# Sums over partitions in a two-block mixer kernel: one 128-column product or four 32-column products

## The chip, the cores and the metric

The kernel runs on one core of one Trainium2 chip. The metric is the device time of one execution in microseconds (us). TensorE (PE) is traced on two tracks: PE shows matmuls, PEld shows the weight loads that go before them. VectorE is DVE, ScalarE is ACT, GpSimd is POOL, SyncE is SP. Several of PE's matmuls are in flight at a time, so their drawn durations (200 to 600 ns) overlap; what counts for time is the distance from one start to the next.

## What is computed

Two transformer-like blocks run one after the other on 512 tokens of width 1024, in float32. The first has adaptive norms, a short convolution beside a two-direction RWKV scan, and a convolutional FFN; the second has an HGRN2 scan beside sliding-window attention, and a gated FFN. What the change touches are the places where a sum over 128 partitions is wanted for a vector or two:

```
mod = silu(c) @ ada_w + ada_b                       # rows turned into columns, 4 or 2 partial rows summed
kk  = kk * rsqrt(max(sum(kk * kk, over a head), 1e-24))
var = mean(square(y - mu), over a head)             # group norm after the RWKV scan
rms_norm(x) = x * rsqrt(mean(x * x) + eps) * g      # token norms ahead of and behind both FFNs
o_hg = rmsnorm(o_hg, hg_norm_w)                     # per head of HGRN2
```

## The kernel before, in words

Activations lie with features on the 128 partitions and tokens along the free axis. A sum over features for 128 tokens is a product on PE: the 128x128 block of squares is the stationary operand (the weights), a column of ones (or two columns that pick a head each, or a quarter of the partitions) is the moving operand, and the result is a column or two for 128 tokens in PSUM. Each such float32 product stands in the trace as two weight loads and two matmuls, which are called two records below; a product of the large stages uses float32r operands and is one record. The program on each engine is an order written out by hand; engines wait for each other on semaphores, and each engine runs its own list strictly in that order.

The order on PE, with the places of such sums (line numbers are those of the kernel before):

- token norms (L610), then the adaptive rows of slots g = 0 to 7: `ada_rows` (L592, four column groups of 32 with `tile_position=(0, 32*q)`) and after each the sums of the slot before it, `ada_sums` (L600, 2 products for each g, 16 in all). ACT copies the rows out of PSUM between the two (L1471); DVE forms `mod` at the end (L2107). Their weights come in four DMAs (L541); slots 6 and 7 come in the last two.
- `W_IN` and its parts, the input projection: `split_product` (L647). `head_sums` (L705, 24 products) stands in it ahead of the last step; ACT and DVE prepare split weights (L1403, L2091).
- gates and transposes, then the scan: 12 chunks in two directions, all as 64x64 tiles (L780, L886 to L927). For eight of the steps there are the second adaptive rows (L967, 32 weight columns on four column groups), and `ada_select` (L978, 4 products each, 32 in all) between the third `dx` and the next `turned`.
- the norm of the RWKV output: means (L1047), gate (L1049), `headpair` sums of squares (L1054, 16 products), roots spread back (L1061), then DVE's L2354 to L2361.
- `W_OUT`, then `blocks_summed` (L617, 4 products of the accumulated squares in `sum_rest`, 4 of the last block in `sum_last`), root, `UP1`, `DOWN1`, again sums (L617, L1082, L1083), `W_IN2` and its interleaved HGRN2 and attention work. The low levels of HGRN2 (L1113 and L1126) are float32 products with 32 weight columns on the four column groups and 32 moving columns, 64 products in one burst.
- `output_sums` (L1215, 16 products), attention, `W_OUT2`, `UP2` with sums beside its first tile (L617, 8 products), `DOWN2`, sums (L617, 8 products), final norm.

Of the kernel before, what the change touches and what calls it, by code (L numbers as in the profile page):

```python
# [14 lines left out]
P = 128  # L15
D = 1024
KB = D // P
# [17 lines left out]
HC = 128  # L35
NH = 4
NB = TX // HC
# [133 lines left out]
def two_blocks(nc, xT, ctxT, vec, con, band, w8, w11, lora, gup, outT):  # L171
    with ExitStack() as ctx:
# [3 lines left out]
        s = {}  # L176
# [5 lines left out]
        banks = [ctx.enter_context(nc.psum_tensor(f"bank{b}", [P, 512], F32)) for b in range(8)]  # L182
# [98 lines left out]
        ident, ones, headones = kcol("ident"), kcol("ones"), kcol("headones")  # L281
        select = kcol("sel", 2, 2)
        quarters = kcol("sums")
        headpair = headones[:, ::HD]
# [6 lines left out]
        hf_b = Area(at_h + KB * TX).take(KB, TX)  # L291
        sq_out2 = Area(0).take(KB, TX)
        acc_out = Area(40100).take(TX)
        acc_down = [Area(at_mix + c * TX).take(TX) for c in range(2)]
# [15 lines left out]
        ada_row = Area(2 * KB * P).take(4, 4 * P)  # L310
        gates = Area(staged).take(2, 2, NC, NJ, L)
        at_scan = staged + 4 * NC * NJ * L
        kk_sq = Area(9 * TT + 4 * TX).take(NJ, TT)
# [6 lines left out]
        ada_row2 = xa.take(2, P)  # L320
# [33 lines left out]
        yst, yc, ysq, y_free, y_free2, y_free3, y_rwkv = (A3.take(4, TX) for _ in range(7))  # L354
# [32 lines left out]
        og, sqg = vv, Area(at_z + NHB * HC).take(4, TX)  # L387
# [101 lines left out]
        sums_b = [banks[2][:, 0:1], banks[3][:, 0:1], banks[0][:, 0:1], banks[2][:, 1:2]]  # L489
# [8 lines left out]
        def _(sp):  # L498
# [12 lines left out]
            def load_stage(name, src, at, begun=0):  # L511

                g = SLOT[name]
                _, n, per = next(st for st in STAGES if st[0] == name)
                for u in range(begun, min(2, n)):
                    load(g + u, 0, src, at + u, FREED[g + u - 2] if g > FIRST else None)
                if n > 3:
                    with sp.Fori(1, n // 2) as i:
                        for u in range(2):
                            by, n0 = FREED[g + u]  # L520
                            step = FREED[g + u + 2][1] - n0
                            load(g + u, i, src, at + u, (by, n0 - step + step * i))
                if n > 2 and n % 2:
                    load(g, n // 2, src, at, FREED[g + n - 3])
# [60 lines left out]
        def _(pe):  # L585
            mm = nc.tensor.matmul

            def ada_rows(w, out):

                for k in range(2):  # L590
                    for q in range(4):
                        last = mm(out[32 * q:32 * q + 32, :].rearrange("r (c m) -> r c m", c=2), siluc[:, 2 * q + k, :],  # L592
                                  w[:, :, 2 * q + k, :], start=k == 0, stop=k == 1, tile_position=(0, 32 * q))
                last.then_inc(s["product"], 1)

            def ada_sums(g):

                pe.wait_ge(s["ada_row"], g + 1)
                for m in range(2 * g, 2 * g + 2):
                    last = mm(banks[3][:, 2 * m:2 * m + 2], ada_row[:, m // 4, P * (m % 4):P * (m % 4) + P], quarters,  # L600
                              start=True, stop=True)
                return last

            norms = [0]
# [9 lines left out]
            def blocks_summed(sums, src, first, last):  # L614

                for b, to in enumerate(sums):
                    ins = mm(to, src[:, P * b:P * b + P], ones[:, 0:1], start=first, stop=last)  # L617
                return ins

            def sum_rest(acc, count):  # L620
# [78 lines left out]
            def head_sums():  # L699

                pe.wait_ge(s["head_sq"], NJ)
                pe.wait_ge(s["taken"], 27)
                for j in range(NJ):
                    for b in range(TT // P):
                        last = mm(banks[7][:, 8 * b + 2 * j:8 * b + 2 * j + 2], kk_sq[:, j, P * b:P * b + P], headpair,  # L705
                                  start=True, stop=True)
                last.then_inc(s["head_sum"], 1)

            def ffn_up(name, used, normed, beside=()):
# [45 lines left out]
            for g in range(8):  # L755
                if g in (0, 3, 6):
                    pe.wait_ge(s[f"ada_in{g // 3}"], 16 if g < 6 else 32)
                ada_rows(ada_w[g], banks[4 + g % 4][:, 0:2 * P])
                if g > 0:
                    ada_sums(g - 1)  # L760
# [10 lines left out]
            def done(name, d, count):  # L771

                if count > 0:
                    pe.wait_ge(s[f"{name}{d}"], count)
# [197 lines left out]
            def ada_select(n):  # L972

                pe.wait_ge(s["ada_row"], 8 + n + 2)
                done("nr", 1, n + 2)
                for u in range(2):
                    for c in range(2):
                        last = mm(banks[4][:, 4 * u + 2 * c:4 * u + 2 * c + 2], ada_row2[:, u, :], select[:, c, :],  # L978
                                  start=True, stop=True)
                last.then_inc(s["ada_turned"], 1)  # L980

            both = (0, 1)
            for n in range(-2, NC):
                m, q = n + 1, n + 2
# [26 lines left out]
                if ada:  # L1011
                    ada_select(n)
# [35 lines left out]
            for j in range(NJ):  # L1048
                mm(banks[4 + j][:, :], gup_sb[:, j * P:(j + 1) * P], g_lo, start=True,  # L1049
                   stop=True).then_inc(s["gate_mm"], 1)  # L1050
            for j in range(NJ):
                pe.wait_ge(s["head_sq"], NJ + j + 1)
                for b in range(4):
                    last = mm(banks[0][:, 8 * b + 2 * j:8 * b + 2 * j + 2], ysq[:, j, P * b:P * b + P], headpair,  # L1054
                              start=True, stop=True)
            last.then_inc(s["head_sum"], 1)
            pe.wait_ge(s["head_root"], 2)
            for j in range(NJ):
                for b in range(4):
                    for e, r in enumerate(HALVES):  # L1060
                        last = mm(banks[j][r, P * b:P * b + P], yst[:, b, j, e:e + 1].broadcast_to([P, HD]), ident,  # L1061
                                  start=True, stop=True)
# [16 lines left out]
            pe.wait_ge(s["squares"], 5 * KB)  # L1079
            blocks_summed(sums_b[0:3], hf_b[:, KB - 1, :], False, True)  # L1080
            last_block = slice(TX - P, TX)
            mm(sums_b[3], acc_down[1][:, last_block], ones[:, 0:1], start=True, stop=False)  # L1082
            mm(sums_b[3], hf_b[:, KB - 1, last_block], ones[:, 0:1], start=False,  # L1083
               stop=True).then_inc(s["square_sum"], 1)
            pe.wait_ge(s["root"], 4)
            root_spread(banks[4], 4)
            root_spread(banks[5], 0)
# [121 lines left out]
            def output_sums():  # L1209

                pe.wait_ge(s["head_sq"], 2 * NJ + NH)
                pe.wait_ge(s["h_o"], NH)
                for hd in range(NH):
                    for n in range(NB):
                        last = mm(banks[2][:, NB * hd + n:NB * hd + n + 1], sqg[:, hd, HC * n:HC * n + HC], ones[:, 0:1],  # L1215
                                  start=True, stop=True)
                last.then_inc(s["head_sum"], 1)

            def roots_spread(hd):
# [1604 lines left out]
```

## Time and profile before

| | us |
|---|---|
| median of 3 runs | 1660.35 (1658.63 to 1661.67) |
| span of the profiled execution | 1657.6 |
| PE busy / PEld busy in it | 1571.5 / 1324.2 |
| DVE / ACT / POOL busy in it | 885.0 / 572.7 / 219.5 |
| mean granted TensorE clock, share of full speed | 0.962 |

The span runs from the first to the last instruction of the profiled execution; the timed runs come out 2.75 us above it at the median. PE is in use in 95% of the span, so the first question for each edit is whether PE's list is what the end waits for at that place.

### The profile page before, as it was taken

The numbers are of one execution on the slowest core, as the hardware profiler recorded it, in microseconds if no ns is written. First come the engines' busy times: TensorE is split into PE (matmuls) and PEld (weight loads), VectorE is DVE, ScalarE is ACT, GpSimd is POOL, SyncE is SP. The second block draws the span as 40 slices with busy tenths as digits, with TensorE's granted clock in tenths as the row PEclk, the third lists the DMA queues.
The fourth block names the chain that finished last, engine by engine and source line by source line (L and its number), as shares of the span: only waits on it lengthen the run. The fifth ranks groups of instructions, "written<-read, shape, count | busy, mean of one in ns | idle before, by whom it ended". The sixth has DMA issues, their size and how long they took to land.

```text
span 1657.6 us, 36556 instructions
## 1 busy us (share of the span) xinstructions
PE 1571.5 (95%) x15540; PEld 1324.2 (80%) x15540; DVE 885.0 (53%) x1417; ACT 572.7 (35%) x987; POOL 219.5 (13%) x230
## 2 busy tenths in 40 slices
PE   7899998999999978999999999999979999999997
PEld 3787886999999766778777887777867788888886
DVE  1624213665566445888887224667454556555222
ACT  3422334332232223434443223535544222323221
POOL 0000002333233010111111121000001011111111
PEclk8899997999999988999999998999979999999999
DMA  8242100332210121222222232221102222222221
GB/s 340 77 147 77 51 26 8 99 106 92 81 42 4 53 77 52 98 79 102 101 81 107 88 104 76 82 79 57 46 26 98 80 93 86 100 101 95 90 102 68
DMA packets 38750, 139.74 MB, mean 84 GB/s; under 512 B 3040, under 2 KB 3552, under 8 KB 38112
## 3 DMA queue, kind: packets, MB, share of 16 engines
q1 hardware_dynamic: 38480, 135.76, 23.4%
q8 instruction: 104, 1.70, 0.4%
q10 hardware_dynamic: 144, 2.10, 0.3%
q14 instruction: 22, 0.18, 0.0%
HBM read 135.75 MB, written 2.10 MB: 83 GB/s over the span
## 4 chain that ended last, share of the span: by engine, by line
PE 86%; DVE 8%; ACT 3%; issue 1%; DMA 0%; POOL 0%; DVEq 0%; SPq 0%; ACTq 0%
PE bank L647 58%; PE bank L780 12%; DVE ffn_sb L2471 2%; PE bank L657 2%; PE bank L967 1%; PE bank L610 1%; PE bank L886 1%; PE bank L908 1%; PE bank L888 1%; PE bank L592 1%; PE bank L1285 1%; PE bank L910 1%; ACT arena L1752 1%; DVE w_in L2091 1%; PE bank L1256 1%
## 5 line engine op out<-in xcount | busy, mean ns | idle before, releaser
L647 PE MATMUL bank<-hf_hi,w_up 128*128 128x512 f32 x1376 | 424.9, 390 | 0.0
L647 PEld LDWEIGHTS bank<-hf_hi,w_up 128*128 128x128 f32 x1376 | 259.1, 188 | 53.6
L647 PE MATMUL bank<-hf_lo,w_up 128*128 128x512 f32 x688 | 271.2, 394 | 4.8 <-DVE w_up L2091 4.3
L647 PE MATMUL bank<-act_hi,w_down 128*128 128x512 f32 x704 | 216.8, 389 | 0.0
L780 PE MATMUL bank<-arena 64*64 64x32 f32 (+2 forms) x4992 | 177.0, 227 | 8.5 <-POOL arena L1930 7.6
L780 PEld LDWEIGHTS bank<-arena 64*64 64x64 f32 x4992 | 170.6, 137 | 13.2 <-issue 8.7
L1403 ACT ACTIVATE w_up<-ring 128x1024 fp32r<-128x1024 f32 x88 | 93.0, 1058 | 215.9 <-PE bank L647 215.9
L2091 DVE TENSOR_TENSOR w_up<-ring,w_up 128x1024 fp32r<-128x1024 f32 x88 | 108.0, 1229 | 105.3 <-ACT w_up L1403 105.2
L647 PEld LDWEIGHTS bank<-hf_lo,w_up 128*128 128x128 f32 x688 | 129.5, 188 | 39.4 <-DVE w_up L2091 13.2
L2471 DVE SCALAR_TENSOR_TENSOR ffn_sb<-ffn_sb 128x512 f32<-128x512 f32 x176 | 151.5, 861 | 5.5
L647 PEld LDWEIGHTS bank<-act_hi,w_down 128*128 128x128 f32 x704 | 132.2, 188 | 27.4
L647 PE MATMUL bank<-act_lo,w_down 128*128 128x512 f32 x352 | 137.1, 389 | 1.3 <-DVE w_down L2097 1.3
L2091 DVE TENSOR_TENSOR w_in<-ring,w_in 128x1024 fp32r<-128x1024 f32 x48 | 58.5, 1223 | 139.9 <-ACT w_in L1403 139.7
L1988 POOL TENSOR_TENSOR act_lo<-ffn_sb,act_hi 128x512 f32 x44 | 72.9, 1656 | 443.5 <-ACT act_hi L1681 429.8
L647 PE MATMUL bank<-hx_hi,w_in 128*128 128x512 f32 x384 | 120.4, 395 | 0.0
L647 PE MATMUL bank<-h_hi,w_in 128*128 128x512 f32 x320 | 98.8, 390 | 0.0
L2097 DVE TENSOR_TENSOR w_down<-ring,w_down 128x1408 fp32r<-128x1408 f32 x32 | 52.1, 1628 | 86.8 <-ACT w_down L1420 86.8
L1403 ACT ACTIVATE w_in<-ring 128x1024 fp32r<-128x1024 f32 x48 | 50.4, 1055 | 138.9 <-PE bank L647 130.9
L1420 ACT ACTIVATE w_down<-ring 128x1408 fp32r<-128x1408 f32 x32 | 44.2, 1381 | 155.6 <-PE bank L647 155.6
L647 PEld LDWEIGHTS bank<-hx_hi,w_in 128*128 128x128 f32 x384 | 73.7, 192 | 15.3
L647 PE MATMUL bank<-hx_lo,w_in 128*128 128x512 f32 x192 | 76.7, 400 | 5.4 <-ACT arena L1478 3.6
L647 PEld LDWEIGHTS bank<-act_lo,w_down 128*128 128x128 f32 x352 | 66.1, 188 | 15.4 <-DVE w_down L2097 1.8
(319 smaller groups left out, 2364.8 us busy)
## 6 DMA issues: line engine op xcount, KB each, us to landing
ring<-w SPq DMA_DIRECT2D x76, 1024.0 KB, 4.7
ring<-w SPq DMA_DIRECT2D x32, 704.0 KB, 4.0
ring<-w SPq DMA_DIRECT2D x64, 256.0 KB, 2.9
arena<-w SPq DMA_DIRECT2D x2, 3072.0 KB, 22.6
x<-xT SPq DMA_DIRECT2D x1, 2048.0 KB, 11.8
arena<-w SPq DMA_DIRECT2D x2, 1024.0 KB, 20.3
x<-xT ACTq DMA_DIRECT2D x1, 2048.0 KB, 8.9
outT<-x SPq DMA_DIRECT2D x4, 512.0 KB, 2.7
```

The lines of the kernel that those rows point to most:

```text
L592: last = mm(out[32 * q:32 * q + 32, :].rearrange("r (c m) -> r c m", c=2), siluc[:, 2 * q + k, :], w[:, :, 2 * q + k, :], start=k == 0, st ...
L610: last = mm(bank[:, 0:t], ones, sq[:, k, :], start=k == 0, stop=k == KB - 1)
L647: ins = mm(out, w[:, a, k, :], of_block(b, k0 + k), start=first and k == 0 and m == 0, stop=last and k == n - 1 and m == 2)
L657: ins = mm(out, w[:, a, k, :], of_block(b, k), start=k == 0 and m == 0, stop=k == KB - 1 and m == 2)
L780: last = mm(out(j, r), lhs(j, r), rhs(j, r), start=True, stop=True)
L886: mm(out[r], sc.ktrt[r, n % 3, j, 0:L], sc.S[r, n % 2, j, :], start=True, stop=False)
L1403: act_f(w[:, 0], slot_view(g)[:, at:at + blocks, :], ACT.Copy).then_inc(s["w_hi"], 1)
L1420: act_f(w_down[half][:, 0], slot_view(g, HALF), ACT.Copy).then_inc(s["w_hi"], 1)
L1988: nc.gpsimd.tensor_tensor(act_lo[:, bass.ds(j, 1), :].rearrange("p a t -> p (a t)"), silu[u], act_hi[:, bass.ds(j, 1), :].rearrange("p a t ...
L2091: V.tensor_tensor(w[:, 1], slot_view(SLOT[name] + u)[:, c * KB:c * KB + KB, :], w[:, 0], ALU.subtract).then_inc(s["w_lo"], 1)
L2097: V.tensor_tensor(w[:, 1], slot_view(SLOT[name] + half, HALF), w[:, 0], ALU.subtract).then_inc(s["w_lo"], 1)
L2471: ins = V.scalar_tensor_tensor(to, pad[u][:, n // 3:n // 3 + GRID_H, n % 3:n % 3 + GRID_W], tap_w[u][:, n:n + 1], to, ALU.mult, ALU.add)
```

## The change

Every sum with one or two moving columns is issued by a helper, `narrow`, as four products: each takes 32 of the 128 weight columns, writes 32 of the 128 PSUM partitions, and is put on its own column group by `tile_position=(0, c)`. The results are the same numbers in the same places. The semaphores and the place of each sum in PE's order are the same. The moving operand is read four times instead of once.

```diff
+            def narrow(out, w, moving, **flags):
+
+                for c in range(0, P, 32):
+                    last = mm(out[c:c + 32], w[:, c:c + 32], moving, tile_position=(0, c), **flags)
+                return last
...
             def ada_sums(g):
-                    last = mm(banks[3][:, 2 * m:2 * m + 2], ada_row[:, m // 4, P * (m % 4):P * (m % 4) + P], quarters,
+                    last = narrow(banks[3][:, 2 * m:2 * m + 2], ada_row[:, m // 4, P * (m % 4):P * (m % 4) + P], quarters,
...
             def blocks_summed(sums, src, first, last):
-                    ins = mm(to, src[:, P * b:P * b + P], ones[:, 0:1], start=first, stop=last)
+                    ins = narrow(to, src[:, P * b:P * b + P], ones[:, 0:1], start=first, stop=last)
```

In the same way `mm` becomes `narrow` in `head_sums` (L705), in `ada_select` (L978), for the `headpair` sums of `ysq` (L1054), for the two products of the last token block (L1082, L1083) and in `output_sums` (L1215). All in all these are 144 products: 16 + 24 + 32 + 16 + 40 + 16.

## Rows read from the trace of the kernel before

**Rows 1.** The page's chain that ended last: its shares by engine.
```profile
PE 86%; DVE 8%; ACT 3%; issue 1%; DMA 0%; POOL 0%; DVEq 0%; SPq 0%; ACTq 0%
```
**Rows 2.** PE groups by line: busy us, mean ns, then idle before them.
```profile
L1126 PE MATMUL bank<-arena 128*32 128x32 f32 x640 | 6.9, 198 | 2.8 <-issue 2.8
```
**Rows 3.** Timeline 1080 to 1083 us: start, us, engine, line; a burst on column groups.
```profile
1080.11 0.61 PE L647 MATMUL bank<-h_hi,w_in 128*128 128x512 f32 x2
...
1080.66 1.30 PE L1113 MATMUL bank<-arena 128*32 128x32 f32 x128
...
1082.22 0.63 PE L647 MATMUL bank<-h_hi,w_in 128*128 128x512 f32 x2
```
**Rows 4.** Timeline, the two halves of a later burst of the same kind.
```profile
1089.39 0.80 PE L1126 MATMUL bank<-arena 128*32 128x32 f32 x68
...
1091.61 0.72 PE L1126 MATMUL bank<-arena 128*32 128x32 f32 x60 [1.43 <-issue]
```
**Rows 5.** The same chain in order of time, 38 to 46 us: start, us, what.
```profile
38.24 0.94 PE bank L600 x4
39.19 1.86 PE bank L592 x16
...
43.86 1.81 PE bank L600 x8
```
**Rows 6.** Issue and landing of the last two row DMAs, and DVE's split weights.
```profile
L541 SPq DMA_DIRECT2D arena<-w x2: 472/1460/2447, 15.2 to 17.7; - x2
...
DMA to landing us min/median/max: 19.9/20.3/20.7
...
42.48 2.36 DVE L2091 TENSOR_TENSOR w_in<-ring,w_in 128x1024 fp32r<-128x1024 f32 x2 [15.98 <-ACT w_in L1403]
```
**Rows 7.** Chain 205 to 235 us, around `head_sums`.
```profile
209.24 6.92 PE bank L705 x48
216.16 18.34 PE bank L647 x96
```
**Rows 8.** Windows: stretch, then busy us per engine, granted clock (PEclk), DMA.
```profile
212.00:213.00 1.00, 1.00 (x9) 1.00 (x9) 0.00 (x0) 0.00 (x0) 0.00 (x0) 0.77 0.58 74
...
219.00:220.00 1.00, 1.00 (x5) 0.78 (x5) 0.00 (x0) 0.00 (x0) 0.00 (x0) 0.82 0.00 0
```
**Rows 9.** Chain in one scan chunk, 420 to 430 us.
```profile
421.09 1.88 PE bank L967 x64
...
427.76 0.98 PE bank L978 x8
```
**Rows 10.** Timeline 454 to 456 us: DVE's last transpose, the end of `turned`.
```profile
454.01 0.45 DVE L2228 STREAM_TRANSPOSE arena<-arena 128x256 f32<-128x256 f32 x1
...
455.28 0.20 PEld L923 LDWEIGHTS bank<-arena 64*64 64x64 f32 x4
```
**Rows 11.** Chain 565 to 574 us, norm of the RWKV output.
```profile
567.45 3.48 PE bank L1054 x32
...
571.85 2.00 PE bank L1061 x16
```
**Rows 12.** Chain at three places where sums end behind another wait.
```profile
637.28 1.99 ACT w_up L1403 x2
...
1019.36 1.89 ACT w_in L1403 x2
...
1196.93 5.01 PE bank L1215 x32
...
1203.21 0.39 ACT arena L1789
```
**Rows 13.** Timeline 1200 us: what ACT does while `output_sums` runs.
```profile
1200.71 2.19 ACT L1882 ACTIVATE arena<-arena 128x512 f32<-128x512 f32 x4
```
**Rows 14.** Chain at the sums beside UP2 and behind DOWN2; ACT's table load there.
```profile
1285.92 1.68 PE bank L617 x16
...
1646.03 1.07 PE bank L617 x8
...
1646.00 1.28 ACT L1397 ACT_TABLE_LOAD   x1
```

More of the change, by code:

```diff
@@ L599, in ada_sums @@
                 for m in range(2 * g, 2 * g + 2):
-                    last = mm(banks[3][:, 2 * m:2 * m + 2], ada_row[:, m // 4, P * (m % 4):P * (m % 4) + P], quarters,
-                              start=True, stop=True)
+                    last = narrow(banks[3][:, 2 * m:2 * m + 2], ada_row[:, m // 4, P * (m % 4):P * (m % 4) + P], quarters,
+                                  start=True, stop=True)
                 return last
@@ L704, in head_sums @@
                     for b in range(TT // P):
-                        last = mm(banks[7][:, 8 * b + 2 * j:8 * b + 2 * j + 2], kk_sq[:, j, P * b:P * b + P], headpair,
-                                  start=True, stop=True)
+                        last = narrow(banks[7][:, 8 * b + 2 * j:8 * b + 2 * j + 2], kk_sq[:, j, P * b:P * b + P], headpair,
+                                      start=True, stop=True)
                 last.then_inc(s["head_sum"], 1)
@@ L977, in ada_select @@
                     for c in range(2):
-                        last = mm(banks[4][:, 4 * u + 2 * c:4 * u + 2 * c + 2], ada_row2[:, u, :], select[:, c, :],
-                                  start=True, stop=True)
+                        last = narrow(banks[4][:, 4 * u + 2 * c:4 * u + 2 * c + 2], ada_row2[:, u, :], select[:, c, :],
+                                      start=True, stop=True)
                 last.then_inc(s["ada_turned"], 1)
@@ L1053, in _ @@
                 for b in range(4):
-                    last = mm(banks[0][:, 8 * b + 2 * j:8 * b + 2 * j + 2], ysq[:, j, P * b:P * b + P], headpair,
-                              start=True, stop=True)
+                    last = narrow(banks[0][:, 8 * b + 2 * j:8 * b + 2 * j + 2], ysq[:, j, P * b:P * b + P], headpair,
+                                  start=True, stop=True)
             last.then_inc(s["head_sum"], 1)
@@ L1081, in _ @@
             last_block = slice(TX - P, TX)
-            mm(sums_b[3], acc_down[1][:, last_block], ones[:, 0:1], start=True, stop=False)
-            mm(sums_b[3], hf_b[:, KB - 1, last_block], ones[:, 0:1], start=False,
-               stop=True).then_inc(s["square_sum"], 1)
+            narrow(sums_b[3], acc_down[1][:, last_block], ones[:, 0:1], start=True, stop=False)
+            narrow(sums_b[3], hf_b[:, KB - 1, last_block], ones[:, 0:1], start=False,
+                   stop=True).then_inc(s["square_sum"], 1)
             pe.wait_ge(s["root"], 4)
@@ L1214, in output_sums @@
                     for n in range(NB):
-                        last = mm(banks[2][:, NB * hd + n:NB * hd + n + 1], sqg[:, hd, HC * n:HC * n + HC], ones[:, 0:1],
-                                  start=True, stop=True)
+                        last = narrow(banks[2][:, NB * hd + n:NB * hd + n + 1], sqg[:, hd, HC * n:HC * n + HC], ones[:, 0:1],
+                                      start=True, stop=True)
                 last.then_inc(s["head_sum"], 1)
```

## The prediction, as it stood before the result

> **What bounds the kernel now.** I read the page's chain first: 86% of what ended last is PE's own work [rows 1], so PE time is worth time unless a local wait says otherwise. Then I read the groups by line for idle time ahead of the sums and of bursts like the new ones, the timeline around each of them for the start-to-start distances, the chain in order of time at each site to see whether the sum or something else is late, and the windows for the clock.
>
> A sum has one or two moving columns, yet its records cannot start closer than its weights load. Sixteen L617 records take 1.68 us in the chain [rows 14] (105 ns each), eight L978 records 0.98 us [rows 9], 32 L1054 records 3.48 us [rows 11] (109 ns). So a sum of two records costs about 0.21 us at full clock, and the 128 weight columns, not the moving columns, set that. In `head_sums` 48 records take 6.92 us [rows 7], 144 ns each, because the granted clock falls from 1.0 to 0.5 (2.4 to 1.2 GHz) inside it [rows 8].
>
> **The price of the new form.** Each sum becomes four products on four column groups, eight records. The trace holds a near twin: L1113 is float32, 32 weight columns on the same four groups, each product again two records, only with 32 moving columns in place of one or two. Its 128 records are drawn over 1.30 us [rows 3]; without the last matmul's tail they take about 1.23 us, 9.6 ns each. The big products around it give the whole cost of the insertion: the second of the pair that starts at 1080.11 would be done two steps of 0.227 us later, at 1080.56, and the second L647 record after the burst starts at 1082.22, so the first was at 1081.99. That is 1.43 us for 128 records: 1.23 us plus 0.20 us for leaving and re-entering the full-width form. The bounds for one record are these. Below: nothing shows less than 9.6 ns; fewer moving columns might give a little, I take none. Above: L967, also 32 weight columns on four groups but 128 moving columns, takes 29 ns (1.88 us for 64) [rows 9]. I take 9.6 ns, since the moving side shrinks rather than grows. A sum then costs 8 x 9.6 = 77 ns instead of 213 ns, and a place where the form changes costs 0.20 us.
>
> The Trainium skill, TensorE: Matmul & The Clock Gate, "Wait — 56ns, not 53.3ns?", says starts never come closer than about 25 ns however few columns move. By that, eight records would cost an estimated 200 ns and the change would give nothing. The L1113 row speaks against it here; it is the page's side of rival B.
>
> **Site by site**, gains at the end of the program:
>
> 1. `ada_sums` (L600). PE runs there at half clock (16 records of rows with 256 columns take 1.86 us), and the chain alternates 0.94 us of sums with 1.86 us of rows [rows 5]. Rows and sums now share one form. Even at twice 9.6 ns, 16 records are 0.31 us, so PE gains 0.6 us for each slot. It cannot keep this: slots 6 and 7 need DMAs that were issued by 17.7 us and land up to 20.7 us later, at 38.4 [rows 6], and the rows of slot 6 now start at 39.19, so 0.7 us are left ahead of them. Behind them, `mod` on DVE stands after two split-weight steps that end at 44.84 [rows 6], while PE ends its sums at 45.67 [rows 5]; another 0.8 us. Sum 1.5 us; bounds 0.8 (if slot 6 gains nothing) and 2.5.
> 2. `head_sums` (L705). 24 sums are 192 records, 1.85 us, and 0.1 us of form change on each side. From 209.24 the next L647 would start at about 211.2 instead of 216.16: 4.95 us. Its weights are there, since PE runs straight on today. Then the clock: it is at 0.5 between a window that shows 0.77 and one that shows 0.82 [rows 8], that is from 212.54 (46% of that microsecond at half) to 219.36; the part behind the sums, 216.16 to 219.36 at half speed, costs 1.6 us. The sparse stretch shrinks to 2 us. A stretch of L617 sums of 1.68 us [rows 14] is followed by full-speed products, so I expect no fall and take the 1.6 us too: 6.5 us. Bounds 4.0 (the fall comes anyway) and 6.6.
> 3. `ada_select` (L978), eight times. The chain in the chunk has only PE in it and 0.98 us for eight records [rows 9]. New: 32 records, 0.31 us, and a form change that the old one had as well (its 0.98 us is 0.86 us of loads and 0.12 us more); I keep 0.18 us, so 0.49 us. Next late would be DVE's transposes for the fourth `nx`, which comes behind `turned`: the last of them ends at 454.46, `turned` ends at 455.28 [rows 10], so 0.49 us earlier is still after them, in early chunks too, where `results` do not come between. 8 x 0.49 = 3.9 us; bounds 2.0 (DVE catches half) and 4.5.
> 4. `ysq` sums (L1054). 128 records, 1.23 us, plus 0.2: 1.43 instead of 3.48 us [rows 11], 2.0 us. Nothing else is late: the root steps of DVE and ACT follow directly. Behind them 16 L1061 records take 2.00 us at half clock until DVE can begin [rows 11]; they may come before the fall now, which would give up to 1.0. I take half of that, 0.5. Bounds 1.5 and 3.1.
> 5. Sums ahead of UP1, behind DOWN1 and in `output_sums` (L1215). No gain. Ahead of UP1 and behind DOWN1 the root waits in ACT's list behind two split-weight steps of 1.9 to 2.0 us [rows 12]. `output_sums` shrinks from 5.01 us [rows 12] by 3.5 us, but the next scores wait for ACT's L1789 [rows 12], which stands behind four L1882 activations that end at 1202.9 [rows 13] whatever PE does. If ACT's cover were gone it would be worth 0.5, 0.5 and up to 3.5 us.
> 6. Sums beside UP2 (L617). 16 records of 1.68 us [rows 14] plus about 0.1 become 64 records, 0.61 us, plus 0.2: 0.95 us. The spread root, its copy and DVE's split weights follow PE, so it is kept: 0.9.
> 7. Sums behind DOWN2. Eight of 1.07 us [rows 14] become 32, some 0.5 us with tail. ACT's table load ends at 1647.28 [rows 14], shortly after the earlier reciprocal would be ready, so 0.4.
>
> **Instruction supply** is the cost on the other side. The change adds 144 x 3 products, each two loads and two matmuls: 1728 instructions. The trace shows what happens when a long run of short ones goes fast: the second L1126 burst stops after 68 records for 1.43 us, released by nothing but issue [rows 4]. L1113 and the five bursts of L1126 are six of 128 records; two of them stop, for 2.8 us together [rows 2]. New bursts on the path are 192 (L705) and 128 records (L1054); the others are 16 to 64. By 2 in 6 for each 128 records that is 0.5 + 0.33, or 0.8 stops, and I charge one: 1.4 us. Bounds 0 and 4.2 (three). The Trainium skill, Runtime: NRT & Kernel Launch, "Instruction fetch mechanics", says that instructions come in blocks of 256, so an estimate is 7 more blocks, and that fetch is hidden because dispatch is slower than the refill; the stop in the row shows that it is not hidden in this form.
>
> **The sum.** 1.5 + 6.5 + 3.9 + 2.5 + 0.9 + 0.4 = 15.7, less 1.4 = 14.3 us. The profiled execution of 1657.6 us would become 1643.3; the median stands 2.75 us above the span, so 1646.0.
>
> **The rivals.**
>
> A. The forecast: gain between 11 and 17 us. Chance 0.77.
>
> B. The column groups bring no overlap for one or two moving columns; each record takes about the 29 ns of L967 [rows 9] instead of 9.6. The change breaks even at 107 / 4 = 27 ns per record, and decides the other way above it. A sum would cost 235 ns against 213; with 104 sums on the path (24, 32, 16, 16, 8, 8) that is +2.3 us, and form changes at `head_sums`, L1054 and UP2 add 0.6; the supply adds nothing at that pace. Result about 1663, slower by 0.17%; at 35 ns a sum costs 280 ns and the result is about 1668, slower by 0.5%. For it: the only such row in the scan has this pace. Against: L967's pace is what its 128 moving columns take, and L1113 shows that with 32 it drops to a third. Chance 0.04 that it ends slower by over 0.2%, 0.04 that it ends within it. The 25 ns of the Trainium skill, TensorE: Matmul & The Clock Gate, would land in the second of these.
>
> C. The records are fast, but what is won comes back. The clock still falls around 212 us (item 2 loses 1.6 and pays some of the last W_INC products at half speed), three stops come, the scan gives half, `ada_sums` gives 0.8: 15.7 - 2.5 - 1.9 - 0.7 - 4.2 = 6.4 us, result 1654. For it: both stops and a fall are in the trace before. Against: they would all have to come together. Chance 0.11.
>
> D. More than the sum: no stop, L1061 at full speed, half of the largest part of item 5 through: 15.7 + 0.5 + 1.7 = about 18, result 1642. Chance 0.04.
>
> **How the numbers follow.** A measurement of this kernel can tell about 0.2% (3.3 us) from no change. Faster by more than that: A, C and D, 0.92. Same: 0.04. Slower: 0.04. The likeliest gives 1646.0. The range has to take in the bounds of the terms and most of C: 1641 to 1653.
>
> **What the profile would show.** L705, L1054, L1215 and L978 groups with four times the records; in the chain 1.9 to 2.0 us for L705 (step 2 right), or 5 us and more (rival B); granted clock 1.0 throughout 205 to 225 us (the 1.6 us right); 0.5 us for each L978 group; `output_sums` short with PE then idle on ACT's L1789 (item 5 right); PE idle released by issue inside L705 or L1054 (supply). The prediction is wrong if records of one moving column do not start about 10 ns apart, if the clock falls at other places because PE's list is sparser, or if DVE rather than PE is late in the scan.

## The result, and the profile after

The changed kernel takes 1647.7 us in the median (1642.0 to 1651.0, 4 runs); the kernel before took 1660.9 beside it. The ratio is 0.9926 with a 95% interval of 0.9901 to 0.9951. Twice more beside the kernel before, with more runs each, it came to 0.9948 (0.9927 to 0.9969) and 0.9957 (0.9940 to 0.9975). The mean of the three, 0.9944, is 9.3 us. So the change makes the kernel faster and the time fell into the forecast range, but the gain is nearer to 9 than to the 14.3 us forecast; that the first set, of 4 runs, came nearer to it (12.3 us by its ratio) than the two later ones is luck. The profiled execution agrees: its span is 1648.1 us, 9.5 us below that of before.

In the changed kernel every line number behind the helper is 6 higher (L647 is L653, L967 is L973, L1061 is L1067). The sums of all sites are now issued by one line, L591 in `narrow`, so they are told apart by place.

The page of the changed kernel: first its chain by engine, which answers to [rows 1], then the instruction queue (packets, MB, share). The kernel before had 104 such packets, 1.70 MB.

```profile
PE 86%; DVE 7%; ACT 3%; DMA 1%; issue 1%; SPq 1%; POOL 0%; DVEq 0%; ACTq 0%
...
q8 instruction: 110, 1.80, 0.5%
```

"issue" is 1% of the chain in both kernels; DMA and SPq are at 1% where they had 0%, and DVE has lost 1%.

PE's groups by line and shape (busy us, mean ns | idle before and its releaser), changed kernel:

```profile
L591 PE MATMUL bank<-k_,arena 128*32 128x2 f32 x448 | 5.9, 176 | 4.6 <-ACT arena L1477 4.2 <-issue 0.4
L591 PE MATMUL bank<-k_,arena 128*32 128x1 f32 x352 | 4.0, 172 | 0.2 <-ACT arena L1715 0.2
L591 PE MATMUL bank<-k_,x 128*32 128x2 f32 x256 | 3.6, 174 | 0.3 <-issue 0.3
```

The third group is `ada_select` in the scan: 8 chunks of 32 records.

The chain in order of time (start us, us, what), changed kernel, around `head_sums`, for [rows 7]:

```profile
206.83 1.28 PE bank L591 x97
208.11 0.39 issue
208.49 0.61 PE bank L591 x49
209.10 16.91 PE bank L653 x96
```

2.27 us from the first sum to the next paired product, where it was 6.92; and the 96 products behind it take 16.91 instead of 18.34 us, because the granted clock stays at 1.0 from 204 to 222 us (in [rows 8] it stood at 0.5). Here is the timeline of the same place:

```profile
206.76 1.35 PE L591 MATMUL bank<-k_,arena 128*32 128x2 f32 x141
208.49 0.61 PE L591 MATMUL bank<-k_,arena 128*32 128x2 f32 x51 [0.39 <-issue]
```

141 records are drawn over 1.35 us, 9.6 ns each: the price that [rows 3] gave. That still holds the last record's own 0.17 us; from start to start they are 8.4 ns apart.

The chain at `ada_sums` and what stands behind it, for [rows 5] and [rows 6]:

```profile
17.94 19.20 DMA arena<-w
37.15 0.04 issue
37.19 1.98 PE bank L598 x16
39.17 0.02 issue
39.19 0.02 ACT arena L1477
...
39.47 1.06 ACT w_in L1409
40.53 0.02 issue
40.55 2.36 DVE w_in L2097 x2
...
45.76 4.59 PE bank L663 x10
```

PE is no longer the chain here; the row DMA is, and then ACT and DVE.

The chain at the `ysq` sums, for [rows 11]:

```profile
561.21 1.22 PE bank L591 x91
...
563.34 1.12 PE bank L1067 x16
```

3.48 became 1.22 us, and the spread of the root behind it takes 1.12 instead of 2.00 us, at full clock now.

Beside UP2, and behind DOWN2 at the very end, for [rows 14]:

```profile
1275.31 0.64 PE bank L591 x58
1275.95 5.67 PE bank L653 x24
...
1636.03 1.28 ACT L1403
...
1637.59 2.09 PE bank L639 x8
```

Where the 9.5 us of this pair of profiles arose is read from the start of the same instruction in both, as after less before: first L657 (now L663) −2.9; start of `head_sums` −2.3; first paired product behind it −7.0; end of W_INC −8.5; first product of the scan −8.5; first head mean behind the scan (L1047, 560.34, now L1053, 554.10) **−6.2**; behind the `ysq` stage −9.4; UP1 −9.2; DOWN1 −8.9; behind `output_sums` −9.0; first product behind the sums beside UP2 −11.6; sums behind DOWN2 −10.0; end −9.5. Every site gave about what it should, but for the scan: it was to give 3.9 us and took 2.3.

What is new in the scan is idle time that only "issue" ends. PE groups of the changed kernel between 262 and 556 us:

```profile
L786 PE MATMUL bank<-arena 64*64 64x32 f32 (+2 forms) x4992 | 178.5, 226 | 10.6 <-POOL arena L1936 7.6 <-issue 2.4 <-DVE arena L2220 0.5
L894 PE MATMUL bank<-x,arena 64*64 64x64 f32 x384 | 23.4, 218 | 0.9 <-issue 0.9
L931 PE MATMUL bank<-arena,x 64*64 64x64 f32 x256 | 19.3, 218 | 0.7 <-issue 0.7
```

The kernel before, between 282 and 556 us (its own wait of 7.6 us for POOL lies ahead of this window, so that one is not new):

```profile
L780 PE MATMUL bank<-arena 64*64 64x32 f32 (+2 forms) x4864 | 170.1, 225 | 0.9 <-DVE arena L2214 0.5 <-issue 0.4
```

The chain of the changed kernel in one chunk shows both, the select's records and the stops (16 and 13 of the 32 records are in the chain):

```profile
304.35 0.24 PE bank L591 x16
304.59 0.27 issue
304.85 0.31 PE bank L591 x13
305.16 7.42 PE bank L786 x236
312.58 0.73 issue
313.31 1.71 PE bank L786 x52
```

### The profile page after: what moved, and what is told of

Same layout as the page of the kernel before. It is cut to its first block, busy times and chain, and to the rows that moved or that the text cites. A ratio compares the mean times of both kernels' runs of the same rounds, so it can differ in the third digit from the quotient of the medians.

```text
span 1648.1 us, 38284 instructions
## 1 busy us (share of the span) xinstructions
PE 1542.5 (94%) x16404; PEld 1295.0 (79%) x16404; DVE 884.6 (54%) x1417; ACT 572.5 (35%) x987; POOL 219.5 (13%) x230
## 4 chain that ended last, share of the span: by engine, by line
PE 86%; DVE 7%; ACT 3%; DMA 1%; issue 1%; SPq 1%; POOL 0%; DVEq 0%; ACTq 0%
PE bank L653 61%; PE bank L786 12%; PE bank L663 2%; DMA arena<-w 1%; PE bank L973 1%; DVE ffn_sb L2477 1%; PE bank L914 1%; DVE w_in L2097 1%; PE bank L892 1%; SPq L509 1%; PE bank L894 1%; PE bank L1291 1%; PE bank L916 1%; ACT arena L1758 1%; PE bank L806 1%
## 5 line engine op out<-in xcount | busy, mean ns | idle before, releaser
L653 PE MATMUL bank<-hf_hi,w_up 128*128 128x512 f32 x1376 | 426.1, 391 | 0.0
L653 PEld LDWEIGHTS bank<-hf_hi,w_up 128*128 128x128 f32 x1376 | 259.9, 189 | 53.9
L653 PE MATMUL bank<-hf_lo,w_up 128*128 128x512 f32 x688 | 272.0, 395 | 4.3 <-DVE w_up L2097 4.3
L653 PE MATMUL bank<-act_hi,w_down 128*128 128x512 f32 x704 | 216.9, 389 | 0.0
L786 PE MATMUL bank<-arena 64*64 64x32 f32 (+2 forms) x4992 | 178.5, 226 | 10.6 <-POOL arena L1936 7.6
L1409 ACT ACTIVATE w_up<-ring 128x1024 fp32r<-128x1024 f32 x88 | 93.0, 1058 | 217.5 <-PE bank L653 217.5
L653 PEld LDWEIGHTS bank<-hf_lo,w_up 128*128 128x128 f32 x688 | 129.9, 189 | 39.6 <-DVE w_up L2097 13.0
L653 PEld LDWEIGHTS bank<-act_hi,w_down 128*128 128x128 f32 x704 | 132.1, 188 | 27.7
L653 PE MATMUL bank<-act_lo,w_down 128*128 128x512 f32 x352 | 137.1, 389 | 1.4 <-DVE w_down L2103 1.4
L653 PE MATMUL bank<-hx_hi,w_in 128*128 128x512 f32 x384 | 119.7, 393 | 0.0
L1409 ACT ACTIVATE w_in<-ring 128x1024 fp32r<-128x1024 f32 x48 | 50.4, 1055 | 139.5 <-PE bank L653 131.0
L653 PE MATMUL bank<-h_hi,w_in 128*128 128x512 f32 x320 | 98.8, 390 | 0.0
L653 PEld LDWEIGHTS bank<-hx_hi,w_in 128*128 128x128 f32 x384 | 72.8, 190 | 15.0
L653 PE MATMUL bank<-hx_lo,w_in 128*128 128x512 f32 x192 | 75.8, 395 | 5.4 <-ACT arena L1484 3.6
L1936 POOL TENSOR_TENSOR arena<-arena 128x256 f32<-128x256 f32 x88 | 60.1, 708 | 135.4 <-ACT arena L1571 100.8
```

The costliest lines, as they stand in the source:

```text
L653: ins = mm(out, w[:, a, k, :], of_block(b, k0 + k), start=first and k == 0 and m == 0, stop=last and k == n - 1 and m == 2)
L786: last = mm(out(j, r), lhs(j, r), rhs(j, r), start=True, stop=True)
L1409: act_f(w[:, 0], slot_view(g)[:, at:at + blocks, :], ACT.Copy).then_inc(s["w_hi"], 1)
L1936: nc.gpsimd.tensor_tensor(to, a, b, ALU.mult).then_inc(s[f"{name}{d}"], 1)
```

## The theories

**S (supply).** PE's instructions arrive in packets that come no closer than some 3.5 us (supposed here; the second set measures it). Wherever PE's list is used up faster than that, PE stops or slows. The scan's own work, thousands of records of about 30 ns, is near this pace already, so 48 more instructions in each chunk (16 become 64) cost about what the short form saves.

**L (luck).** The stops and the granted clock differ from one execution to the next; the scan's missing 6 us are of that kind.

## First set: the scan

`e1_after_again` is the changed kernel, unchanged.

> The changed kernel once more, beside the three that follow, as their yardstick. Theory S (supply): PE gets its instructions in blocks that come no closer than about 3.5 us; the scan ran at that pace already, so the 48 instructions that each ada_select gained cost about what its shorter weight loads saved. Then this is again near 1648 us, and the stretch from the first L973 to the start of L1053 is 277 to 280 us (277.4 before, 279.7 in the changed kernel's profile). Theory L (luck): the profiled execution was a slow one, and the scan normally gains the 3.9 us of the prediction. Then the stretch is about 273.5 us and the median about 1646.

Measured: 1649.9 us (1644.0 to 1658.2, 12 runs), ratio 0.9948 (0.9927 to 0.9969). The scan takes 276.8 us, just under what S gave and 3.3 above what L gave. In `e2_scan_wide` the select has its wide form back, all else is as changed:

```diff
-                        last = narrow(banks[4][:, 4 * u + 2 * c:4 * u + 2 * c + 2], ada_row2[:, u, :], select[:, c, :],
+                        last = mm(banks[4][:, 4 * u + 2 * c:4 * u + 2 * c + 2], ada_row2[:, u, :], select[:, c, :],
```

> The changed kernel with ada_select as before, four products of 128 weight columns; all else narrow. Theory S: the scan stretch is 277.4 us as before, and the time is the same as or up to 2.3 us less than that of the changed kernel (1645.5 to 1648), with a smaller spread between executions. Theory L: 3.9 us more than the changed kernel, about 1651.5.

Measured: 1649.5 us (1642.5 to 1653.2, 9 runs), ratio 0.9933 (0.9912 to 0.9955). By the ratios that is 2.5 us less than `e1_after_again`, give or take 5 us by the two intervals; the 3.9 us more of theory L lie outside. `e3_scan_merged` issues the select wide, but with both column pairs of `select` moved at once, so that there are two products in a chunk where there were four (and sixteen in the changed kernel):

```diff
-                    for c in range(2):
-                        last = narrow(banks[4][:, 4 * u + 2 * c:4 * u + 2 * c + 2], ada_row2[:, u, :], select[:, c, :],
-                                      start=True, stop=True)
+                    last = mm(banks[4][:, 4 * u:4 * u + 4], ada_row2[:, u, :], select.rearrange("p b q -> p (b q)"),
+                              start=True, stop=True)
```

> The changed kernel with ada_select as two products of 128 weight columns and four moving columns (the two selections side by side): per step 4 records and 8 instructions, instead of 8 and 16 before and 32 and 64 in the changed kernel. Loads save 0.43 us a step on any theory. Theory S: this keeps it, 8 x 0.43 = 3.4 us less than with four wide products, and some more from 8 instructions fewer: scan stretch 273 to 274 us, time 1642 to 1644. Theory L: about the changed kernel's own best, 0.5 us above it, about 1646.5.

Measured: 1641.7 us (1638.8 to 1647.3, 6 runs), ratio 0.9909 (0.9882 to 0.9936), just below what S gave and 5 us below what L gave. `e4_scan_only` is the kernel before with the short form in the select alone.

> The kernel before with ada_select alone narrow. Theory S: no gain, 1660.9 to 1663. Theory L: 3.9 us less than before, about 1657.

Measured: 1657.9 us (1651.1 to 1665.5, 12 runs), ratio 0.9987 (0.9967 to 1.0006); the 3.9 us of step 3 would have been 0.9976. The middle, a gain of 2.2 us, lies between the theories, and the interval holds both 3.9 us and no gain, so the times alone do not decide; the length of the scan does. It is given below for all kernels of the study.

## Second set: the parts alone, and the supply by itself

`f1_head_only` is the kernel before with `narrow` in `head_sums` alone.

> The kernel before with one edit: head_sums alone uses the form of four products. Forecast's step 2: head_sums takes 1.9 to 2.3 us instead of 6.92, no fall of the granted clock around it, together 6.5 us less: a median near 1653 when the kernel before shows 1659.5. The rival (the clock falls by its own account, whatever the sums are): in the second profile of the changed kernel the clock stood at 0.5 from 213.5 to 216.7 us although the sums had ended before 213; then the gain is 4.9 us plus or minus 1.6, near 1654.5. The profile tells them apart better than the times: the granted clock between 205 and 222 us, and the distance from the last product before head_sums to the first paired product behind W_INC.

Measured: 1652.8 us (1648.4 to 1658.3, 11 runs), ratio 0.9960 (0.9941 to 0.9979), 6.6 us by the ratio. Its interval, 3.5 to 9.8 us, holds the rival's 4.9 as well; what tells them apart in this profile is the clock. The chain:

```profile
209.80 1.71 PE bank L591 x123
211.51 8.56 PE bank L653 x48
```

Without a stop this time, 6.92 us are 1.71, and the granted clock is 1.0 in all windows from 204 to 222 us.

`f2_rest_only` is the changed kernel with `head_sums` and `ada_select` back in the wide form.

> The changed kernel with head_sums and ada_select back in the wide form, so the four-product form is left in ada_sums, the sums of ysq, beside UP1, DOWN1, UP2, DOWN2 and in output_sums. Forecast's steps 1, 4, 6, 7: 1.5 + 2.5 + 0.9 + 0.4 = 5.3 us less than before, near 1654. If the split of the work is right, this gain and that of head_sums alone add up to the gain of the kernel with the merged select less 2.4 us (17.8 - 2.4 = 15 by its medians), or to that of the changed kernel (9.5 to 10). A rival: the row DMAs' landing (37.1 to 38.6 us in the profiles so far) takes most of step 1, and clock falls elsewhere the rest: 3 us, near 1656.5.

Measured: 1653.4 us (1648.7 to 1659.9, 12 runs), ratio 0.9958 (0.9937 to 0.9979): 7.0 us by the ratio against 5.3 expected, and the rival's 3 lies outside the interval (which ends at 3.5 us). Both gains together are 13.6 us, and the kernel with the merged select had 15.1, of which 2.4 were expected from the merging. The parts add up within their intervals. Against the changed kernel's 9.3 us they are 4.3 us too many; their intervals together (some 5 us) still allow that, but it is no check of the sum.

`f3_halves` is the kernel with the merged select, each sum as two products of 64 columns:

```diff
-                for c in range(0, P, 32):
-                    last = mm(out[c:c + 32], w[:, c:c + 32], moving, tile_position=(0, c), **flags)
+                for c in range(0, P, 64):
+                    last = mm(out[c:c + 64], w[:, c:c + 64], moving, tile_position=(0, c), **flags)
```

> The kernel with the merged select, but each sum is two products of 64 weight columns on two column groups instead of four of 32: half as many instructions. Theory S (instruction supply is the limit of short bursts, about 3.5 us for each packet of the instruction queue): head_sums' 96 records come without a stop; at 27 to 38 ns each (107 ns for 128 columns, halved, with and without a part of the overlap that brings four groups from 27 to 9.6 ns) it takes 2.6 to 3.6 us where the four products and their stop take 2.3, and all sums on the path together cost 1.5 to 3 us more: 1643 to 1645. If two groups overlap as well as four do (107/2/2.8 = 19 ns), 1.8 us for head_sums and the result is that of the merged select, 1641.5, with fewer stops.

Measured: 1645.7 us (1642.1 to 1647.3, 5 runs), ratio 0.9911 (0.9885 to 0.9936). The chain at its `head_sums`:

```profile
205.64 2.90 PE bank L591 x96
208.54 11.50 PE bank L653 x54
```

No stop, 30 ns a record, 2.90 us where four products and their stop took 2.27. If a load of half the columns takes half of 107 ns, two groups overlap 1.8-fold (53 / 30), where four overlap 2.8-fold (27 / 9.6); that a load goes by its columns is assumed in both. Over the whole kernel the two forms can't be told apart by time.

`f4_head_x4` issues the sums of `head_sums` four times over:

```diff
-                for j in range(NJ):
-                    for b in range(TT // P):
+                for again in range(4):
+                    for j in range(NJ):
+                        for b in range(TT // P):
```

> The changed kernel with head_sums issued four times over (the same sums into the same places): 768 records, 1536 instructions in one burst. Theory S (packets of the instruction queue arrive no closer than about 3.3 to 3.5 us, and each feeds 128 records): the burst takes 16 to 21 us and breaks into pieces of about 128 records (1.25 us) with stops of about 2 us released by issue, so 22 to 27 ns per record over all. Theory L (the stops are chance events of about 1 us, two in six bursts of 128 records): 7.4 us plus two stops, 9 to 10 us in all.

Measured: 1669.0 us (1 run), a span of 1667.0. The timeline of PE:

```profile
209.29 1.35 PE L591 MATMUL bank<-k_,arena 128*32 128x2 f32 x141
211.35 1.31 PE L591 MATMUL bank<-k_,arena 128*32 128x2 f32 x128 [0.72 <-issue]
214.81 1.88 PE L591 MATMUL bank<-k_,arena 128*32 128x2 f32 x128 [2.14 <-issue]
218.54 1.88 PE L591 MATMUL bank<-k_,arena 128*32 128x2 f32 x128 [1.84 <-issue]
221.99 1.88 PE L591 MATMUL bank<-k_,arena 128*32 128x2 f32 x128 [1.57 <-issue]
225.44 1.76 PE L591 MATMUL bank<-k_,arena 128*32 128x2 f32 x115 [1.57 <-issue]
```

This is the clearest picture of the study. The burst lasts 18 us, not 7.4. It breaks after 141 records and then after exactly 128, four times, and a record is a weight load and a matmul: 256 instructions. From the second piece on they start 3.45 to 3.7 us apart, and this does not depend on how fast the piece itself goes: 1.31 us at full clock, 1.88 us at the 0.5 that the windows show from 213 us on. The DMA queues between 209 and 227 us hold this line:

```profile
q8 instruction: 5, 0.08, 1.8%
```

Five packets of 16 KB, at 212.5, 216.3, 219.6, 223.0 and 226.5 us, 3.3 to 3.8 us apart; the next piece starts 2.2 to 2.4 us behind each of the first four. The Trainium skill, Runtime: NRT & Kernel Launch, "Instruction fetch mechanics", gives blocks of 256 instructions; the pieces of 128 records agree with that. What it says further, that the fetch hides behind dispatch, does not hold here: 27 ns a record (3.45 us for 128) is what the supply sustains for this form, while inside the pieces the records start 8.4 to 8.8 ns apart at full clock and 13.3 at half. Only the first 141 records, fed from what had been fetched ahead, come without a stop. By 3.5 us for 256, an instruction costs 13.7 ns once the reserve is used up.

Theory S is shown for a dense burst. The theory of chance stops gave 9 to 10 us for this one and falls.

The place of the stops says the same. In all eight profiles of kernels with the same instructions ahead of `head_sums` as the changed one (after, e1, e2, e3, g1, g2, g3, g4), and in f4, the first stop comes behind record 141, for 0.39 to 0.93 us. In f1, with 192 instructions (96 records) fewer ahead of it because its `ada_sums` are wide, all 192 records come without one. If packets end 96 records later there, one ends at record 109 and the next at 237, behind the burst; 141 would then be the last 13 records of a packet and one whole packet. This reading fits all ten profiles, but no run was made for it.

## Third set: the best version, and the scan again

`g1_merged_again` is `e3_scan_merged` once more, `g4_after_third` the changed kernel once more.

> The kernel with the merged select once more, beside the changed kernel on the same chip: is it really the better one? Theory S: 2.5 to 4.5 us below the changed kernel (the scan was 276.8 and 279.7 us long in the two profiles of that one, 275.2 in this one's). Theory L: no more than 1 us below.

> The changed kernel as it is, as the yardstick of this call: about 1649, ratio 0.993 to 0.995. Theory S: in the scan (first product of a chunk to the first of the head means) 277 to 280 us with 3 to 5 us of stops released by issue, as in its two profiles so far, against 277.5 us and 0.6 us of stops in the kernel before.

Measured: g1 1640.7 us (1639.2 to 1648.1, 6 runs), ratio 0.9902 (0.9879 to 0.9924); g4 1651.4 us (1641.8 to 1657.8, 12 runs), ratio 0.9957 (0.9940 to 0.9975). The two intervals do not meet. The merged select is the better version, by more than the expected 2.5 to 4.5 us in this set (0.0055 is 9 us), but by 3.2 us in the scan, below; the means of both over the sets, 0.9906 and 0.9944, are 6.3 us apart. The other 3 us were not found at any instruction that differs (see the last section).

`g2_merged_out_wide` puts `output_sums` back into the wide form:

```diff
-                        last = narrow(banks[2][:, NB * hd + n:NB * hd + n + 1], sqg[:, hd, HC * n:HC * n + HC], ones[:, 0:1],
+                        last = mm(banks[2][:, NB * hd + n:NB * hd + n + 1], sqg[:, hd, HC * n:HC * n + HC], ones[:, 0:1],
```

> The kernel with the merged select and output_sums back in one wide product for each sum. Forecast's step 5 says that output_sums is covered by ACT's four activations, so that its form is worth nothing: within 1 us of the kernel with the merged select, and PE's wait behind output_sums shorter by what the sums are longer (3.5 us). Rival: some of the 3.5 us came through, and this one is 1 to 3.5 us slower.

Measured: 1641.7 us (1639.4 to 1643.4, 5 runs), ratio 0.9891 (0.9871 to 0.9912): not to be told from g1. In its chain:

```profile
1183.85 5.78 PE bank L1220 x32
1189.63 0.97 PE bank L1261 x4
...
1190.90 0.39 ACT arena L1794
```

From the end of the spread ahead of it to PE's next work behind ACT are 7.49 us here (1183.85 to 1191.34), 6.55 us in g1 (1181.04 to 1187.59), and it was 6.71 in the kernel before (1196.93 to 1203.64, [rows 12]). So the wide form costs 0.2 us in the kernel before, where its sums take 5.01 us, and 0.9 in g2, where they take 5.78. Of the 3.5 us by which the sums are shorter (4.5 in g2), no more comes through.

`g3_merged_narrow` splits each merged product over the four groups:

```diff
-                    last = mm(banks[4][:, 4 * u:4 * u + 4], ada_row2[:, u, :], select.rearrange("p b q -> p (b q)"),
+                    last = narrow(banks[4][:, 4 * u:4 * u + 4], ada_row2[:, u, :], select.rearrange("p b q -> p (b q)"),
```

> The kernel with the merged select, where each of the two merged products is split over the four column groups: 8 products instead of 2 in each chunk, 32 instructions instead of 8 (the changed kernel has 64, the kernel before 16). Theory S: PE's own time falls by some 0.2 us in each chunk (4 records of 107 ns, 0.43 us, become 16 of 9.6 ns, 0.15 us, with 0.1 to 0.2 us more for the last one's tail), but 24 more instructions cost up to 24 x 13.7 ns = 0.33 us of supply (3.5 us for a packet of 256): nothing gained, the scan 275 to 277 us. Theory L: 8 x 0.2 = 1.6 us less, the scan 273.6 us.

Measured: 1647.4 us (1638.0 to 1650.8, 6 runs), ratio 0.9922 (0.9895 to 0.9948). That is 3 us above g1 by the ratios, with intervals that overlap. In the scan:

| kernel | select | scan, us | stops ended by issue, us | lost to the clock, us | scan without it |
|---|---|---|---|---|---|
| before | wide, 8 records | 277.5 | 0.6 | 2.4 | 275.1 |
| e2 | wide | 277.7 | 1.0 | 1.1 | 276.6 |
| f1 | wide | 279.2 | 1.1 | 3.9 | 275.3 |
| f2 | wide | 280.3 | 0.7 | 4.3 | 276.0 |
| after | narrow, 32 records | 279.7 | 4.9 | 2.2 | 277.5 |
| e1 | narrow | 276.8 | 3.9 | 2.8 | 274.0 |
| e4 | narrow | 278.9 | 2.8 | 5.8 | 273.1 |
| g4 | narrow | 278.9 | 3.4 | 3.8 | 275.1 |
| f4 | narrow | 278.3 | 5.2 | 1.3 | 277.0 |
| e3 | merged, 4 records | 275.2 | 1.1 | 2.2 | 273.0 |
| g1 | merged | 275.9 | 1.6 | 2.3 | 273.6 |
| g2 | merged | 276.7 | 1.6 | 2.7 | 274.0 |
| f3 | merged | 273.8 | 1.5 | 0.0 | 273.8 |
| g3 | merged and narrow, 16 records | 275.7 | 2.7 | 2.2 | 273.5 |

The scan is from the first record of L967 to the first of L1047 (in the other kernels the lines that answer to them). Stops are the issue parts of the idle times of all PE groups between them. The clock column is the sum over windows of 5 us of 5 x (1 − granted clock).

Means (the narrow ones without f4, a kernel with other `head_sums`): wide 278.7 us, narrow 278.6, merged 275.4. Without the clock's part: 275.8, 274.9, 273.6. The stops: 0.9, 3.8, 1.5. With f4 the narrow ones are 278.5, 275.3 and 4.0. The last column spreads over 4.4 us among the narrow kernels, so whether the select's short form gains or loses 1 us can't be told. The forecast 3.9 us is not there: the mean difference is 0.1 us, and 0.9 without the clock's part (0.5 with f4). g3 is where S put it: the narrow form of the merged product gains nothing over its wide form, and its stops are longer, 2.7 against 1.5 us.

That the stops of the scan are the supply's, and not chance, shows in their places. Counted from PE's first matmul record, the changed kernel's three profiles (after, e1, g4) stop behind the same numbers of records: 2310, 2940 and 3443 in all three, 3818 in after and g4, each time for 0.47 to 1.09 us. The distances, 630, 503 and 375, are 5, 4 and 3 times some 126 records, about one packet. And 11 of the 13 stops of over 0.4 us in these three scans end 2.2 to 2.5 us behind the start of an instruction packet (the other two 2.8 and 3.2), as the pieces of f4 do.

Adding up the chain's pieces by line over the scan shows where the saving goes. The select itself costs 7.8 us in the wide kernels (eight times 0.98), 2.9 to 3.3 in the narrow ones, 4.3 in the merged ones, 1.9 in g3. "issue" costs 1.3 in the kernel before and 1.7 to 2.0 in the other wide ones, then 3.7 to 5.9, then 1.9 to 2.6, and 3.7. And L780, unchanged work, takes 181.6 to 183.8 us, then 182.9 to 185.0 (the last, e4, lost most to the clock), 181.8 to 182.2, and 182.7. So of 4.8 us that the narrow form saves (7.8 less the mean of 3.05), 3.0 go into stops (a mean of 1.7 against 4.7), and about 1 us more goes into L780 (a mean of 182.4 against 183.5), where slower starts and the clock's part are not told apart. The select's rows in g1 and in a fast chunk of the changed kernel:

```profile
417.39 0.54 PE bank L983 x4
```

```profile
421.09 0.36 PE bank L591 x32
```

0.54 us in 8 instructions (g1, the first line) against 0.36 us in 64 (the changed kernel, the second): the former wins in a stage that is short of instructions.

## Why the prediction was right, and where its steps were not

The predicted 1646.0 us is 1.7 below the median, and 1641 to 1653 holds it; so would it hold the 1651 of g4. But the gain of 9.3 us, the mean of three sets, lies between rival C's 6.4 and the 11 to 17 of the forecast. The direction and the mechanism were right, one term of the sum was not, and others that came out larger than forecast made good for a part of it.

**The price of a record, 9.6 ns, and rival B.** Right, with 141 records in 1.35 us. `narrow`'s records start that close with two moving columns just as L1113's do with 32 (8.4 and 8.7 ns from start to start). The Trainium skill, TensorE: Matmul & The Clock Gate, "Wait — 56ns, not 53.3ns?", and its 25 ns between starts stand against the measurement, which decides: the rule does not bind for these records on four column groups.

**1, `ada_sums`: 1.5 forecast, 2.9 measured** (bounds 0.8 and 2.5, so outside them). PE did wait for the row DMA, as argued, which landed at 37.14 us instead of 38.4. The error was in the second half: DVE's split-weight steps that end at 44.84 were taken for a fixed wall. They were not. [rows 6] has them waiting 15.98 us for ACT, and ACT's list was itself waiting for PE's rows, which stand behind the sums (L1403 starts at 41.40, behind the copy at 41.12). In the chain of the changed kernel ACT's L1409 comes directly behind ACT's copy of PE's rows (L1477) at 39.19, and DVE starts at 40.55 instead of 42.48. W_IN then gives 0.6 us back (−2.9 to −2.3). A wait that ended on an engine which in turn was held by the thing that got faster is no bound. In all kernels with narrow `ada_sums` the first L663 starts between 44.8 and 47.3 us, in those without (before, where it is L657, e4, f1) between 48.6 and 49.4.

**2, `head_sums`: 6.5 forecast, 6.2 measured** (the shift grows from −2.3 to −8.5), 0.4 us of it given back in a stop; and 6.6 in f1 by itself. Both halves were right here: 6.92 us became 2.27, and the clock's fall behind it went away. But it went away in only six of the nine profiles with the four-product form. In e1, e2 and g2 a fall came all the same, half as long, and so it did in f3; all three profiles with wide sums (before, e4, f2) have the long one. So one third of the profiles lose some 1.7 us that the forecast had counted as won. From the start of the sums to the end of W_INC the wide kernels take 25.4 us each, the nine 19.8 in the mean: 5.6 us.

**3, `ada_select`: 3.9 forecast, 2.3 lost in this pair of profiles, nothing gained over the set.** This is the step that went wrong: the wait that ends the saving is PE's own supply of instructions, not DVE, and it was put at nothing in the scan. Its own cost was even better than forecast (0.62 us less per chunk instead of 0.49), and the rival wait that was watched, DVE's transposes, did not appear. What was left out was the supply: "Instruction supply" was costed for the new bursts on the path only, by counting stops in L1113 and L1126, with one stop of 1.4 us in all, and `ada_select`'s 32 records were taken for too few to matter. The cost depends on the density of the whole stretch around them, not on the burst's length. The scan of the kernel before draws 8384 records in 277.5 us, 4.2 us for each 128, little above the 3.5 us of a packet; L780 goes at 33 ns a record, and L886 to L927 at 29, which is 3.7 us for 128. The row that showed the effect was there, [rows 4]; it was read as a count of events instead of as a rate.

**4, `ysq`: 2.5 forecast, 3.1 measured**, at the upper bound. 3.48 to 1.22 us, and all of L1061's 0.88 us where half was counted.

**5: nothing forecast, nothing found.** The shift goes from −9.4 to −9.2 at UP1 and −8.9 at DOWN1, and to −9.0 behind `output_sums`; g2 shows the last by itself. ACT's lists there cover the sums, as [rows 12] and [rows 13] said.

**6, beside UP2: 0.9 forecast, 1.0 measured** (1.68 to 0.64). The shift is −10.6 before it and −11.6 behind it; the 1.6 from −9.0 to −10.6 belong to no site: windows of 5 us there put 6.9 us down to the clock in the kernel before and 5.2 in the changed one. **7, behind DOWN2: 0.4 forecast, 0.4 measured** (from the sums' begin to L633's: 1.99 to 1.57). But L633 itself then ran at half clock, 2.09 for 1.17 us, and 0.9 was lost at the end. Between the two sites the shift falls from −11.6 to −10.0: the windows there show 1.7 us lost to the clock in the changed kernel and none in the kernel before. So what the clock gave ahead of UP2 it took back behind it.

**The supply, 1.4 forecast.** 0.4 in `head_sums`, and in the scan, where it was not looked for, 4.6 us in this pair ("issue" 1.3 and 5.9 in the chain) or 3.0 by the means. Together that is 5.0, more than the upper bound of 4.2, or 3.4. This is the term that was mis-sized, and it takes most of what step 3 was to give.

## What to carry to other kernels

Splitting a sum with few moving columns over column groups makes it nearly three times cheaper, but with four times the instructions: do it where PE's list around it is sparse, and not where short records come at 30 ns for a long time. There, fewer and wider products (here two of four columns for four of two) give more. Before an edit adds instructions, count those of 3.5 us around it: near 256 there is no room. The scan of the kernel before has some 210, and up to 240 in L886 to L927, and that was too near.

## What the runs showed of the hardware

In f4's burst the sustained supply is one packet of 256 instructions each 3.3 to 3.8 us. What was fetched ahead covered 141 records of a burst in nine profiles and all 192 in f1, so a short one seems free; where the list stops depends on how many instructions stand ahead.

The granted clock's falls are a cost that shifts with the kernel's phase. The same kernel, in two profiles (changed kernel, then `e1_after_again`), at the same place of the output stage:

```profile
1214.01 1.90 PE bank L1262 x8
...
1217.08 1.98 PE bank L1278 x16
1219.06 6.59 PE bank L1291 x24
```

```profile
1213.37 1.10 PE bank L1262 x8
...
1215.63 1.09 PE bank L1278 x16
1216.73 5.67 PE bank L1291 x24
```

2.6 us for the same instructions. From the first head mean behind the scan to the end of the program the changed kernel took 1094.0, 1087.7 and 1087.7 us in its three profiles. Six more profiles hold the same instructions there (e2, e3, f2, f4, g1, g3), and all nine lie at one of two levels: 1087.7 to 1088.3 us (e1, e3, g1, g4) or 1093.7 to 1094.3 (after, e2, f2, f4, g3). These 6 us are as much as the largest step above, and why a single pair of profiles can't size a term of 2 us. They also show in the times: four of g1's six runs are at 1639 to 1641 us and the others at 1646 and 1648, and five of g3's six are at 1646 to 1651 with one at 1638. So what stands between g1 and g3, and half of what stands between g1 and the changed kernel, can be how often each level came up. What sets the phase was not tried.
